# A decoder layer with PEER retrieval: places of picks by item, earlier peer_v gathers, f32 matmuls for the gates

### What does this kernel compute?

```python
s1, i1 = lax.top_k(s[..., 0, :], PEER_TOPK)
s2, i2 = lax.top_k(s[..., 1, :], PEER_TOPK)
cand = (s1[..., :, None] + s2[..., None, :]).reshape(b_, t_, PEER_HEADS, PEER_TOPK * PEER_TOPK)
...
top_s, pos = lax.top_k(cand, PEER_TOPK)
ids = jnp.take_along_axis(cand_id, pos, axis=-1)
g = jax.nn.softmax(top_s, axis=-1).astype(h.dtype)
...
a = gelu(jnp.einsum('nd,nkd->nk', hx, expert_u[e])) * ge
return jnp.einsum('nk,nkd->nd', a, expert_v[e])
```

### Which lines change?

The place of a pick (`place`) was unit, then rank in the list, then row block, then item; now it is unit, then item, then row. The home of a pick is the least place with its id, so other picks are skipped than before, though as many. Unit 1's ids are searched in two parts: among unit 0's ids as soon as they are known (`look_back`), and among its own when those are spread over the partitions. The names of a pick's two sub-keys are turned before they are joined to one id. The gates go home by 16 f32 matmuls a unit where there were 96 in bf16 (each gate in three bf16 parts). `peer_v` items are gathered in turns from the 13th gather where it was the 17th; 4 `peer_u` items are gathered whole where there were 6; there are 14 slots at first and 16 later, where there were 12 and 14.

```diff
-SLOTS, MORE_SLOTS = RING, 2
+SLOTS, MORE_SLOTS = RING + 2, 2
 WIDER_AT = 2 * SLOTS
 PICKS = ITEMS * P
-PARTS = 3
+UNIT_PICKS = PICKS // UNITS
 BATCH = 8
 SKIP = 2.0 * EXPERTS
-GATHERS = [("u", _i) for _i in range(HALF)]
-for _i in range(HALF):
-    GATHERS += [("v", _i), ("u", HALF + _i)]
-GATHERS += [("v", _i) for _i in range(HALF, ITEMS)]
-WHOLE_ITEMS = 6
-IDS_STEP = 4
+U_AHEAD = 12
+GATHERS = [("u", _i) for _i in range(U_AHEAD)]
+for _i in range(ITEMS - U_AHEAD):
+    GATHERS += [("v", _i), ("u", U_AHEAD + _i)]
+GATHERS += [("v", _i) for _i in range(ITEMS - U_AHEAD, ITEMS)]
+WHOLE_ITEMS = 4
+IDS_STEP = 3
+HOME_STEPS = (5, 9)
...
-        slot = [sb(f"slot{s}", (last + s) % RING * wide, [P, D]) for s in range(SLOTS)]
-        slot += [sb(f"slot{SLOTS + s}", (RING + 2 + s) * wide, [P, D]) for s in range(MORE_SLOTS)]
-        id_row = sb("id_row", (RING + 2) * wide, [P, PICKS])
+        slot = [sb(f"slot{s}", (last + s) % RING * wide, [P, D]) for s in range(RING)]
+        id_row = sb("id_row", (RING + 2) * wide, [P, PICKS + HALF])
...
+        slot += [sb(f"slot{RING + k}", at, [P, D])
+                 for k, at in enumerate((A - wide, E, (RING + 2) * wide, (RING + 3) * wide))]
...
             def turn_picks(u):
 
-                pe.wait_ge(picks_ready, u + 1)
-                pe.transpose(bank[0:2 * TOPK, ID_BANK[1], 0:P], picked[:, u, 0:2].rearrange("p a k -> p (a k)"), eye)\
+                pe.wait_ge(named_ready, u + 1)
+                pe.transpose(bank[0:2 * HALF, PICK_BANK, 0:P], named[:, u].rearrange("p k m -> p (k m)"), eye)\
                   .then_inc(picks_turned, 1)
 
             def spread_ids(u):
 
                 pe.wait_ge(picksT_out, u + 1)
                 for b in range(4):
-                    if 4 * u + b >= 2:
-                        pe.wait_ge(id_row_out, 4 * u + b - 1)
-                    for k in range(4 * b, 4 * (b + 1)):
-                        mm = pe.matmul(bank[:, ID_BANK[b % 2], P * (k % 4):P * (k % 4 + 1)],
-                                       name_of[:, k:k + 1].broadcast_to([2 * TOPK, P]), picksT[:, u], start=True, stop=True)
+                    if u == 1 and b == 3:
+
+                        pe.wait_ge(id_row_out, 5)
+                    for m in range(4 * b, 4 * (b + 1)):
+                        mm = pe.matmul(bank[:, ID_BANK[u][b], P * (m % 4):P * (m % 4 + 1)],
+                                       name_of[:, m:m + 1].broadcast_to([2 * HALF, P]), picksT[:, u], start=True, stop=True)
                     mm.then_inc(id_row_spread, 1)
...
                 pe.wait_ge(spread_ready, u + 1)
-                if u == 0:
-                    pe.wait_ge(id_row_out, 8)
                 for m in range(HALF):
-                    for a in range(2):
-                        for part in range(PARTS):
-                            mm = pe.matmul(bank[:, SHARE_BANK[a], ITEMS * m:ITEMS * (m + 1)], at_row[u][:, m],
-                                           spread[u][:, m, 2 * part + a], start=(u == 0 and m == 0 and part == 0),
-                                           stop=(u == 1 and part == PARTS - 1), skip_group_check=True)
-                if u == 1:
-                    mm.then_inc(summed_up, 1)
+                    at = 2 * ITEMS * (m % 8)
+                    mm = pe.matmul(bank[:, SHARE_BANK + m // 8, at:at + 2 * ITEMS], at_row[:, m],
+                                   spread[:, m].rearrange("p a n -> p (a n)"), start=(u == 0 and m % 8 == 0),
+                                   stop=(u == 1), skip_group_check=True)
+                mm.then_inc(brought_home, 1)
...
                 for j in range(QUARTERS):
-                    mm = pe.matmul(bank[OWN * j:OWN * (j + 1), Y_BANK], own_weight[:, :, i], slot[SLOT_OF[n]][:, 512 * j:512 * (j + 1)],
+                    mm = pe.matmul(bank[OWN * j:OWN * (j + 1), Y_BANK], acted[:, i], slot[SLOT_OF[n]][:, 512 * j:512 * (j + 1)],
                                    start=(i == 0), stop=(i == ITEMS - 1), skip_group_check=True)
                 mm.then_inc(v_used, 1)
...
                     if i == IDS_STEP:
                         turn_picks(1)
                         spread_ids(1)
+                    if i == IDS_STEP + 1:
                         sum_dots(0, i - 1)
-                    if i > IDS_STEP:
+                    if i > IDS_STEP + 1:
                         sum_dots(i - 2, i - 1)
-                    if i == HALF - 4:
-                        bring_home(0)
-                    if i == HALF - 1:
-                        bring_home(1)
+                    if i in HOME_STEPS:
+                        bring_home(HOME_STEPS.index(i))
...
-                link(dve.scalar_tensor_tensor(out=ids[:], in0=along(picked[:, u, 0], 2, TOPK), scalar=float(KEYS),
-                                              in1=along(picked[:, u, 1], 2, TOPK), op0=ALU.mult, op1=ALU.add))
-                link(dve.transpose(idsT[:].rearrange("p a m -> p (a m)"), ids[:].rearrange("p a k -> p (a k)")))
-
-                link(dve.tensor_scalar(id_half[:], idsT[:, 0], first, None, ALU.mult))
-                dve.scalar_tensor_tensor(out=row_id[:, u], in0=idsT[:, 1], scalar=second, in1=id_half[:], op0=ALU.mult,
-                                         op1=ALU.add).then_inc(rows_ready, 1)
-                dve.wait_ge(rows_ready, u + 1)
+                found_names = picked[:, u, 0:2].rearrange("p k (o t) -> p k o t", o=1).broadcast_to([P, 2, 2, TOPK])
+                link(dve.tensor_copy(names[:], found_names))
+                link(dve.transpose(namesT[:].rearrange("p k a m -> p (k a m)"), names[:].rearrange("p k a t -> p (k a t)")))
+
+                link(dve.tensor_scalar(name_half[:], namesT[:, :, 0], first, None, ALU.mult))
+                dve.scalar_tensor_tensor(out=named[:, u], in0=namesT[:, :, 1], scalar=second, in1=name_half[:], op0=ALU.mult,
+                                         op1=ALU.add).then_inc(named_ready, 1)
+                dve.wait_ge(named_ready, u + 1)
+                link(dve.scalar_tensor_tensor(out=row_id[:, u], in0=named[:, u, 0], scalar=float(KEYS), in1=named[:, u, 1],
+                                              op0=ALU.mult, op1=ALU.add))
                 dve.tensor_copy(rows_of[:, HALF * u:HALF * (u + 1)], row_id[:, u]).then_inc(ids_ready, 1)
...
+            def search(into, u, known):
+
+                dve.max_index(into[:, 0:BATCH], row_id[:, u, 0:BATCH], known)
+                link(dve.max_index(into[:, BATCH:HALF], row_id[:, u, BATCH:HALF], known))
+
+            def look_back():
+
+                link(dve.tensor_copy(id_row[:, UNIT_PICKS:UNIT_PICKS + HALF], row_id[:, 1]))
+                search(found, 1, id_row[:, 0:UNIT_PICKS + HALF])
+                link(dve.tensor_copy(found_f[:], found[:]))
+                link(dve.tensor_scalar(late_f[:], found_f[:], float(UNIT_PICKS), float(PICKS), ALU.is_ge, ALU.mult))
+                link(dve.tensor_tensor(found_f[:], found_f[:], late_f[:], ALU.add))
+
+            def search_own(u):
+
+                dve.wait_ge(id_row_out, 4 * (u + 1))
+                if u == 0:
+                    search(found, 0, id_row[:, 0:UNIT_PICKS])
+                    link(dve.tensor_copy(found_f[:], found[:]))
+                else:
+                    search(found_late, 1, id_row[:, UNIT_PICKS + HALF:])
+                    link(dve.tensor_copy(late_f[:], found_late[:]))
+                    link(dve.scalar_tensor_tensor(out=found_f[:], in0=late_f[:], scalar=float(UNIT_PICKS), in1=found_f[:],
+                                                  op0=ALU.add, op1=ALU.min))
+
             def find_homes(u):
 
-                dve.wait_ge(id_row_out, 4 * (u + 1))
-                known = id_row[:, 0:PICKS // UNITS * (u + 1)]
-                dve.max_index(found[:, 0:BATCH], row_id[:, u, 0:BATCH], known)
-                link(dve.max_index(found[:, BATCH:HALF], row_id[:, u, BATCH:HALF], known))
-                dve.tensor_copy(found_f[:], found[:])
...
-                at = home_u[:, 0]
-                dve.tensor_scalar(home_u[:, 1], at, 4, 7, ALU.logical_shift_right, ALU.bitwise_and)
-                dve.tensor_scalar(home_u[:, 2], at, 11, None, ALU.logical_shift_right)
-                dve.tensor_scalar(home_u[:, 3], at, 7, TOPK - 1, ALU.logical_shift_right, ALU.bitwise_and)
-                link(dve.tensor_scalar(home_u[:, 4], at, HALF - 1, None, ALU.bitwise_and))
-                link(dve.tensor_copy(home_f[:], home_u[:, 1:5]))
-                link(dve.scalar_tensor_tensor(out=home_at[:, u], in0=home_f[:, 0:2], scalar=float(TOPK), in1=home_f[:, 2:4],
-                                              op0=ALU.mult, op1=ALU.add))
+                dve.tensor_scalar(home_u[:, 1], home_u[:, 0], P - 1, None, ALU.bitwise_and)
+                link(dve.tensor_scalar(home_u[:, 2], home_u[:, 0], 7, None, ALU.logical_shift_right))
+                link(dve.tensor_copy(home_at[:, u], home_u[:, 1:3]))
+
             def share_out(u):
 
```

(97 more changed lines are left out.)

44 lines of the change are left out of this document (21 added, 23 removed).

### What did one profiled run look like?

The page is one execution under the profiler, slowest core; times in us unless marked ns, Lnnn a source line. Parts: engine busy times, 40 slices in busy tenths (PEclk is TensorE's granted clock), DMA queues, the critical chain, the costliest instruction groups (busy, mean ns, idle before and its releaser), DMA issues.

```text
span 447.2 us, 8770 instructions; the slowest of 8 cores (436.0 to 447.2 us)
## 1 busy us (share of the span) xinstructions
PE 357.5 (80%) x3782; PEld 245.3 (55%) x3782; DVE 175.6 (39%) x360; ACT 174.2 (39%) x325; POOL 99.1 (22%) x92
## 2 busy tenths in 40 slices
PE   0386999979996999964666869999889998677663
PEld 0364778767875776520223348789756776444110
DVE  4973143466677686210106476698030000000000
ACT  3632122147356784200002228886535655332000
POOL 2210000008800000000000535059424443332000
PEclk9999799989998999985656559999989999998587
DMA  8999999999999999999999999999999999999841
GB/s 201 332 331 326 346 336 339 317 326 328 344 345 341 347 337 330 339 346 339 329 346 338 348 326 336 340 320 342 336 343 330 332 341 315 341 339 347 298 174 48
DMA packets 23052, 143.29 MB, mean 320 GB/s; under 512 B 4643, under 2 KB 5300, under 8 KB 6105
## 3 DMA queue, kind: packets, MB, share of 16 engines
q1 hardware_dynamic: 11996, 83.27, 55.2%
q0 software_dynamic: 9216, 58.83, 38.8%
q10 hardware_dynamic: 1802, 0.63, 0.7%
HBM read 150.72 MB, written 0.28 MB: 338 GB/s over the span
## 4 chain that ended last, share of the span: by engine, by line
DMA 55%; PE 37%; DVE 2%; SPq 2%; ACT 2%; issue 1%; ACTq 0%; POOLq 0%; DVEq 0%
DMA ring<-in_tiles 40%; PE bank L732 11%; DMA slot<-in_peer_u,rows_once 8%; DMA slot<-in_peer_v,rows_once 7%; PE bank L742 6%; PE bank L425 4%; PE bank L776 3%; PE bank L753 2%; PE bank L411 2%; PE bank L412 2%; PE bank L439 2%; PE bank L415 2%; DVE ring_lo L1057 1%; PE bank L764 1%; SPq L380 1%
## 5 line engine op out<-in xcount | busy, mean ns | idle before, releaser
L988 ACT COPY rowsT<-bank 128x512 f32<-128x512 f32 x128 | 66.0, 603 | 47.8 <-PE bank L732 47.8
L732 PE MATMUL bank<-consts,slot 128*128 128x128 f32 x512 | 64.5, 281 | 9.6 <-DMA slot<-in_peer_u,rows_once 7.6
L732 PEld LDWEIGHTS bank<-consts,slot 128*128 128x128 f32 x512 | 58.1, 145 | 24.3 <-DMA slot<-in_peer_u,rows_once 12.7
L411 PE MATMUL bank<-h_hi,w_hi 128*128 128x256 f32 x128 | 39.5, 309 | 27.5 <-DVE ring_lo L1057 27.5
L776 PE MATMUL bank<-slot,own_weight 128*32 128x512 f32 x256 | 43.1, 746 | 15.4 <-DMA slot<-in_peer_v,rows_once 13.4
L1447 POOL DMA_INDIRECT slot<-in_peer_v,rows_once x32 | 36.5, 1141 | 49.7 <-PE bank L776 31.3
L411 PEld LDWEIGHTS bank<-h_hi,w_hi 128*128 128x128 f32 x128 | 27.1, 212 | 33.6 <-DVE ring_lo L1057 19.7
L823 ACT CAST w_hi<-ring 128x1024 fp32r<-128x1024 f32 x24 | 24.2, 1046 | 51.8 <-DMA ring<-in_tiles 50.5
L439 PE MATMUL bank<-ring,hnT 128*32 128x256 f32 x256 | 28.1, 595 | 13.9 <-DMA ring<-in_tiles 13.3
L412 PE MATMUL bank<-h_lo,w_hi 128*128 128x256 f32 x128 | 38.7, 302 | 0.0
L415 PE MATMUL bank<-h_hi,ring_lo 128*128 128x256 f32 x128 | 38.5, 301 | 0.0
(11 more groups left out here) (288 smaller groups left out, 507.0 us busy)
## 6 DMA issues: line engine op xcount, KB each, us to landing
ring<-in_tiles SPq DMA_DIRECT2D x76, 1024.0 KB, 30.8
xT<-in_xT SPq DMA_DIRECT2D x4, 512.0 KB, 7.8
small<-in_small SPq DMA_DIRECT2D x1, 922.0 KB, 25.5
bias<-bias_rows ACTq DMA_DIRECT2D x4, 128.0 KB, 14.5
slot<-in_peer_v,rows_once POOLq DMA_INDIRECT x32, 32.6
slot<-in_peer_u,rows_once POOLq DMA_INDIRECT x26, 24.7
out<-y_rows SPq DMA_DIRECT2D x1, 256.0 KB, 2.0
consts<-in_const SPq DMA_DIRECT2D x1, 193.0 KB, 15.2
```

The costliest lines, as they stand in the source:

```text
L411: pe.matmul(dst, hi[:, at], h_hi[:, c], start=(c == 0), stop=False)
L732: mm = pe.transpose(bank[:, b, P * (c % 4):P * (c % 4 + 1)], slot[SLOT_OF[n]][:, P * c:P * (c + 1)], eye)
L988: act.copy(rowsT[i % 2][:, 4 * b:4 * (b + 1)].rearrange("p c r -> p (c r)"), bank[:, b])\
```

### How fast was the old version?

| | before |
|---|---|
| time, median of 3 runs | 454.71 us |
| span of the profiled core (core 3, the slowest) | 447.2 us |
| spans of the eight cores | 436.0 to 447.2 us |
| TensorE busy | 357.5 us (80%) |
| VectorE, ScalarE busy | 175.6, 174.2 us (39% each) |
| chain that ended last | DMA 55%, TensorE 37% |
| moved by all queues | 143.29 MB, mean 320 GB/s |
| `peer_u` item on TensorE: transposes, dots | 64.5 us and 34.6 us for 32 items |
| `peer_v` item on TensorE | 43.1 us for 32 items |
| search of an id list (4096 entries, 8 ids) | 4.42 us |

### Did it help?

Faster: a run takes 0.78% less time than it did.

The kernel after the change took 451.36 us (median of 5 runs, 448.96 to 452.64), beside 454.74 us for the kernel before in the same job: a ratio of 0.9922, 95% interval 0.9898 to 0.9946, so 0.5 to 1.0% faster. In a later job the same kernel took 448.89 us (6 runs) beside 454.98 us, ratio 0.9894 (0.9786 to 1.0002). Times are medians of all executions; the ratios leave out executions in which one die (cores 0 to 3 or 4 to 7) was disturbed.

The account below looks back on a forecast made before the run. The prediction took the DMA engines as the bound where the change acts. From 454.7 us it took 7 for the tail and 1 for bytes, and added 2 for other cores: 448.7 us, range 442.5 to 454.5.

Parts of the forecast that it names:

- Which resource sets the end: End of the kernel: the DMA engines bind, and how they run dry sets the end; last gather lands at 441.90 us.
- The uneven tail and its cause: DMA engines after 410 us: about 13 us idle, because skips by rank fall on rows of always the same engines.
- Its size: Gain from evening out the DMA tail: 7 of 13 us come back, 6 left for chance unevenness.
- Fewer bytes: Gathers: two whole items fewer and early items with hardly a skip cut 58.83 MB by 0.4 MB, about 1 us.
- The term for other cores: Slowest of eight cores: core 5, also near 447 us, may have less tail than core 3; 2 us off the gain.
- The other parts cost little: Rest of the change: little cost; the 13th gather needs weights some 15 us sooner, which the other edits about give.
- fewer matmuls: Bringing weights home: with early search and shorter lists, fewer matmuls give about the 15 us by which weights are needed sooner.
- TensorE has slack afterwards, since it then waits for gathers: TensorE after the weights are home: it waits for gathers and so has time to spare; no size given.
- The way to slower: First peer_v item: tail has another cause and stays, TensorE stands for weights, releases slots late; 457 us, slower 0.11.

### Why was the prediction right in its direction and left something out?

The main cause of the measured outcome, 451.4 us beside 454.7, is where the skipped rows fall. With only the old order of places put back in the new kernel, the time rose from 448.9 to 453.0 us beside a kernel before of 454.9 (medians; the intervals of the two kernels' ratios to the kernel before overlap). Clear of noise is the mean end of cores 4 to 7, whose DMA engines had no dry stretch, that is, no time in which the gathers' queue was empty: 438.6 us with the new order, 442.4 us with the old one, and 442 to 443 us for the kernel before. Of these 3.8 us about 0.8 us are bytes, since the old order also gathers 0.22 to 0.30 MB more. On the cores that do run dry the change loses a part again, and there its f32 home matmuls stand out: with three bf16 parts instead the kernel took 443.3 us.

The places don't do it alone. With the new places and the f32 homes, but slots, whole items, turns and the items at which the homes are done as in the kernel before, the time was 448.5 us, but cores 4 to 7 ran dry too (DMA share 0.77 to 0.90 from 340 to 360 us) and ended at 441.3 us, only 1.6 us earlier than with the kernel before.

- **Which resource sets the end.** The prediction said the DMA engines, by the way in which they run dry. Right: the last thing in the chain before TensorE's few closing matmuls was a `peer_v` gather on every core, before and after.
- **The uneven tail and its cause.** The prediction laid the 13 us of idle DMA share after 410 us on core 3 to skips by rank that always spare the same engines. Core 3's idle share fell to 3.9 us. The picks, counted from the reference for the given inputs, give 58.83 MB for core 3 before, and 58.45 MB for core 3 and 57.48 MB for core 6 after, within 0.01 MB of the profiles. That the same rows always go to the same engines no trace row shows. The Trainium skill, "DMA: Bandwidth & Descriptors", section "The descriptor swizzle", states that each engine writes eight partitions, two runs of four that lie 32 apart. By that map, an estimate from this page and the counted picks, each engine serves four neighbouring ranks, and the fullest engine had 28 to 41 rows more than the mean of its core before and 12 to 27 after. By the same estimate the new order takes 24.0, 12.1, 11.8 and 16.3 rows off that excess on cores 4, 5, 6 and 7 of the new kernel, and these cores ended 5.6, 3.4, 1.7 and 4.5 us earlier with it than with the old order, which is the same ranking. This supports the explanation and doesn't prove it.
- **Its size.** The prediction took 7 us for it, from core 3's tail. On core 3 in the profiled executions, before and after, the span fell by 6.8 us, beside 7 + 1 us forecast. Over cores 4 to 7 the new order was worth 3.8 us (442.4 to 438.6), bytes included. So the size was near on the core from which it was taken, which had a longer tail than most, and too large by nearly half as a gain of the slowest core.
- **Fewer bytes.** 0.4 MB was forecast; core 3 moved 0.37 MB less. Right; the 1 us for it wasn't measured by itself.
- **The term for other cores.** 2 us were taken off because core 5 might have less tail. It had: before the change its DMA share was still 0.97 from 420 to 430 us, where core 3's was 0.65. What made it late was a dry stretch (0.41 from 340 to 345 us). It ended 3.8 us earlier, but it wasn't what held the time: cores 4, 6 and 7 ended 7.2, 13.5 and 5.5 us later than before.
- **"The other parts cost little", "fewer matmuls".** This step failed. The matmuls are fewer and dearer: a home (the matmuls that add up one unit's gates) of 96 bf16 matmuls took 2.56 us of TensorE, at full clock on core 3 and at a clock of 0.81 on core 0 alike, one of 16 in f32 4.47 us at 0.81. Until its first `peer_v` item TensorE frees a slot every 3.7 us and the DMA engines empty one in 2.7 us, so each us on its path drains the queue, and on the die whose TensorE also paused, for 4.2 to 6.6 us, the queue ran dry. Bringing the gates home in three bf16 parts, 48 matmuls of 64 columns a unit, took 5.6 us off (448.9 to 443.3), and leaving out 14 of 16 groups 6.0 us. The 96 matmuls of the old form weren't put back in the new kernel; by the durations the f32 form costs about 2 x 1.9 us more than they do. The f32 homes aren't the only cause of a dry stretch: the kernel before had one on cores 5 and 7 and a weaker one on cores 0 and 1, and the bf16 form still has a short one.
- **"TensorE has slack afterwards, since it then waits for gathers".** Half right. At full clock it takes 4.24 us for a `peer_v` and a `peer_u` item together, and the DMA engines 2 x 2.7 us for their gathers, so it gains on them. But it didn't wait: from 360 to 400 us it was busy for all 40 us on every core after the change, and before it on every core but core 3 (33.7 us). The DMA share was 0.99 there all the same.
- **The way to slower.** The prediction's rival had TensorE standing at the first `peer_v` item for weights and freeing slots late. Slots were freed late, but TensorE didn't stand: on core 6 it was busy without a gap from 320 to 340 us, with the homes and transposes. And starting the `peer_v` turns at the 17th gather again changed nothing (448.8 us), so the early turns neither starve nor help.

The sum came near (448.7 us forecast, 451.4 us measured, and 448.9 us in a later job) partly by luck: a tail term too large for the slowest core stood against a cost that was missing.

### What carries over to other kernels?

When a gather skips rows, look at which rows: here the same number of skips was worth about 3 us more when they no longer went by rank, and a DMA share that sinks for 30 us at the end of a queue (0.97, 0.65, 0.24) was the first sign. A busy DMA engine hides how deep its queue still is: compare the pace at which slots are freed with the pace at which their gathers are done in each stage, and count every us of the freeing engine's path in the stage where it is slower, even if that engine is faster later. Count matmuls by their duration in the trace and not by their number; in f32 a one-hot matmul with 128 weights cost more than three in bf16 (4.47 / 16 = 0.28 us against 3 x 0.04 us).

### What did the runs show of the hardware that was not expected?

TensorE pauses before single matmuls with no semaphore behind them, mostly of up to 2 us and once of 5.4 us, appear between 264 and 300 us in every traced kernel, and each time on the cores of one die alone: in the first profiles cores 4 to 7 (4.2 to 6.6 us in all after the change, 1.8 to 4.2 us before), in those of the two later jobs cores 0 to 3. They go with GpSimd issuing its gathers in quick succession: on core 6 after the change twelve gathers are issued from 263.1 to 280.8 us, the last ten 1.3 us apart, and the pauses fall from 274.6 to 282.3 us, and in the kernel before core 5 has a second burst of issues from 302.5 to 323.7 us and 2.9 us of pauses before its home matmuls from 320.6 to 324.6 us. The burst alone isn't enough, since core 0 has the same one and no pause; what TensorE lacks then is open. In the kernel after the change the die with the pauses is the late one in both jobs.

TensorE's granted clock was 0.81 on all eight cores from about 181 to 341 us of the profiled execution after the change, outside its stretches at half clock, on cores 0 and 1 alone of the one before. With it the step of a `peer_u` item takes 3.7 us where it takes 3.1 us at full clock. Cores 0 to 3 ended earlier than before in spite of it, so it isn't enough to make a core late.
